# Rotary exchange of 16-row blocks: eight small DMAs in place of a permutation product

**Profile.** One profiled execution on the slowest core, in us unless ns is written; L12 is line 12 of the kernel. 1 busy time (PEld: TensorE's weight loads), 2 busy tenths in 40 slices (PEclk: granted clock), 3 DMA queues, 4 the chain that ended last, 5 costly groups with the idle time before them and its releaser, 6 DMA issues.

```text
span 2586.5 us, 32804 instructions
## 1 busy us (share of the span) xinstructions
PE 2510.2 (97%) x12818; PEld 2103.8 (81%) x12818; DVE 1618.7 (63%) x2541; ACT 1217.1 (47%) x1856; POOL 1135.5 (44%) x759
## 2 busy tenths in 40 slices
PE   5999999999999999999999999999999999999998
PEld 3788898877888888878788888888888888888886
DVE  7564998487555656675833366666776777754343
ACT  4343888344444443332533345544666666642132
POOL 0322544428787773444487334224332223325233
PEclk9999999999999999999999999999999999999999
DMA  6134001322221226553333322212111111157442
GB/s 274 66 108 145 1 1 66 114 79 93 90 82 74 90 102 238 185 175 106 109 109 119 122 74 80 92 66 98 58 50 63 61 58 50 58 208 272 150 183 98
DMA packets 84458, 275.81 MB, mean 107 GB/s; under 512 B 9392, under 2 KB 9520, under 8 KB 84304
## 3 DMA queue, kind: packets, MB, share of 16 engines
q1 hardware_dynamic: 84304, 273.71, 29.9%
HBM read 219.54 MB, written 54.13 MB: 106 GB/s over the span
## 4 chain that ended last, share of the span: by engine, by line
PE 77%; DVE 11%; ACT 5%; DMA 2%; issue 2%; POOL 1%; SPq 1%; DVEq 0%; ACTq 0%; POOLq 0%
PE ps L614 11%; PE ps L616 11%; PE ps L615 11%; PE ps L985 7%; PE ps L987 7%; PE ps L986 7%; PE ps L848 5%; PE ps L825 4%; PE ps L1042 2%; PE ps L806 2%; PE ps L807 2%; DVE wf L3055 2%; PE ps L1044 2%; PE ps L1043 2%; DVE wr L2397 1%
## 5 line engine op out<-in xcount | busy, mean ns | idle before, releaser
L3386 POOL TENSOR_TENSOR hl<-raw,hl 128x1024 fp32r<-128x1024 f32 x161 | 405.4, 2520 | 919.9 <-ACT hl L1401 919.7
L614 PE MATMUL ps<-ht,hl 128*128 128x512 f32 x1552 | 627.7, 404 | 16.6 <-DVE ht L2446 9.5
L616 PE MATMUL ps<-ht,hl 128*128 128x512 f32 x1552 | 608.3, 392 | 0.0
L615 PE MATMUL ps<-ht,hl 128*128 128x512 f32 x1552 | 607.4, 391 | 0.0
L614 PEld LDWEIGHTS ps<-ht,hl 128*128 128x128 f32 x1552 | 293.2, 189 | 78.1 <-DVE ht L2446 9.6
L616 PEld LDWEIGHTS ps<-ht,hl 128*128 128x128 f32 x1552 | 292.6, 189 | 63.8
L615 PEld LDWEIGHTS ps<-ht,hl 128*128 128x128 f32 x1552 | 293.3, 189 | 55.9 <-issue 1.4
L3462 POOL TENSOR_SCALAR wf<-wf,st 128x1024 f32<-128x1024 f32 (+1 forms) x192 | 168.9, 879 | 315.7 <-DVE st L2586 315.6
L1401 ACT ACTIVATE hl<-raw 128x1024 fp32r<-128x1024 f32 x163 | 171.5, 1054 | 176.1 <-PE ps L1044 67.0
L2386 DVE TENSOR_TENSOR ps<-ps,wf 128x512 f32<-128x512 f32 x116 | 80.8, 697 | 152.1 <-PE ps L987 151.9
L2600 DVE TENSOR_TENSOR wr<-ps,wr 128x512 fp32r<-128x512 f32 x192 | 101.0, 554 | 89.8 <-ACT wr L1657 87.3
(11 more groups left out here) (286 smaller groups left out, 5313.0 us busy)
## 6 DMA issues: line engine op xcount, KB each, us to landing
raw<-in_wst SPq DMA_DIRECT2D x243, 512.0 KB, 3.5
wf<-scratch_rows SPq DMA_DIRECT2D x32, 512.0 KB, 5.4
scratch_g<-wf SPq DMA_DIRECT2D x22, 512.0 KB, 2.6
wf<-scratch_g SPq DMA_DIRECT2D x44, 256.0 KB, 4.3
wf<-in_xT SPq DMA_DIRECT2D x16, 512.0 KB, 7.6
htf<-in_wst SPq DMA_DIRECT2D x16, 512.0 KB, 15.4
scratch_ys<-wr SPq DMA_DIRECT2D x16, 512.0 KB, 4.6
ht<-scratch_ys SPq DMA_DIRECT2D x32, 256.0 KB, 5.8
```

The source lines that it names most:

```text
L614: self.op.matmul(out, wh, xh[:, c], start=(j == 0), stop=False)
L615: self.op.matmul(out, wh, xl[:, c], start=False, stop=False)
L616: t = self.op.matmul(out, wl, xh[:, c], start=False, stop=(j == kt - 1))
L3386: self.op.tensor_tensor(K.hl[:, u * 2048 + 1024:u * 2048 + 2048], K.raw[:, i % 3 * 1024:(i % 3 + 1) * 1024], hi.bitcast(F32), ALU.subtract ...
```

**Old kernel.**

- Time, median of 3 runs: 2590.92 us (2589.76 to 2591.01)
- Profiled execution, its span: 2586.5 us
- PE (TensorE matmul) busy: 2510.2 us, 97%
- DVE (VectorE) busy: 1618.7 us, 63%
- ACT (ScalarE) busy: 1217.1 us, 47%
- POOL (GpSimd) busy: 1135.5 us, 44%
- Share of TensorE in the chain that ended last: 77%
- DMA queue q1, share of 16 engines' span: 29.9%
- Sum and norm on VectorE (L2488, L2491), third tail: 1.21 and 1.22 us
- Weight copy on ScalarE (L1401), mean of one: 1054 ns

**Task.**

```python
def rmsnorm(x, g):
    xf = x.astype(jnp.float32)
    y = xf * lax.rsqrt(jnp.mean(xf * xf, axis=-1, keepdims=True) + EPS)
    return (y * g.astype(jnp.float32)).astype(x.dtype)

def rotate_half(a):
    a1, a2 = jnp.split(a, 2, axis=-1)
    return jnp.concatenate([-a2, a1], axis=-1)

def apply_axial_rope(x, cos, sin):
    xr, xc = jnp.split(x, 2, axis=-1)
    rot = jnp.concatenate([rotate_half(xr), rotate_half(xc)], axis=-1)
    return x * cos + rot * sin

# first_block, SEQ 1024, D_MODEL 1024, 8 query heads and 2 key heads of 64
proj = h @ w_in[l]
q, k, v, z = jnp.split(proj, [...], axis=-1)
q = rmsnorm(q.reshape(B, S, N_Q_HEADS, HEAD_DIM), g_q[l])
k = rmsnorm(k.reshape(B, S, N_KV_HEADS, HEAD_DIM), g_k[l])
q = apply_axial_rope(q, cos, sin)
k = apply_axial_rope(k, cos, sin)
attn = block_attention(q, k, v)
```

**Patch.** The permutation product and its matrix are gone. ScalarE, after the square root of the tail, issues eight DMAs of 16 rows x 4 KB that copy the scaled rows, with neighbouring blocks exchanged, into the tile that held the squares; one semaphore counts them. The minus sign of rotate_half is put into the sine table. The sine product reads that tile in place of PSUM and writes it in place; it stands in the third part of the tail on VectorE, and in the second before. The cosine product, which overwrites the scaled rows, still waits for the exchange.

```diff
@@ -719,18 +719,10 @@
         self.attention = self.attend1()
 
         def qk_tail(p, n):
-            y, s = 18 + 2 * (p % 2), 19 + 2 * (p % 2)
+            s = 19 + 2 * (p % 2)
             self.empties(p % 2, ("square", n), ("scaled", n))
             yield
             self.sums([s], [("square", n)], 2, 2, ("in", n))
-            self.consts()
-            self.wait_ge(*K.at("scaled", n))
-            for h in (0, 1):
-                self.bank_free(6 + h)
-                t = self.op.matmul(K.bank(6 + h), K.c_perm, K.w(y)[:, HALF[h]], start=True,
-                                   stop=True)
-            t.then_inc(*self.done("rotated", n))
-            self.empties(3, ("sined", n))
             yield
             self.spread(22, 2, ("in", n), [("normed", n)])
             yield
@@ -1532,6 +1524,15 @@
             self.op.activation(K.wrr(tiles[hh])[o, :], K.wrr(tiles[hh])[a, :], ACT.Copy
                                ).then_inc(*self.done("stackhi2", *key, hh))
 
+    def exchange(self, y, s, u, n):
+
+        K = self.K
+        self.wait_ge(*K.at("scaled", n))
+        for b in range(8):
+            to, of = 16 * b, 16 * (b ^ 1)
+            self.op.dma_start(s[to:to + 16, :], y[of:of + 16, :]
+                              ).then_inc(*self.lands("rotated%d" % u, "rotated", n))
+
     def stack_values(self, pair, tiles, key):
         K = self.K
         ps = v3(K.ps[pair][:, :])
@@ -1557,6 +1558,7 @@
                                K.p("gk")).then_inc(*self.done("scaled", n))
             yield
             self.sqrt(2, 2, 1.0 if n < 4 else 1.0 / 64, K.eps64 if n < 4 else K.eps, ("in", n))
+            self.exchange(y, s, p % 2, n)
             yield
             self.wait_ge(*K.at("normed", n))
             if n < 4:
@@ -2479,10 +2481,10 @@
             if n:
                 self.wait_ge(*K.at("spread", ("in", n - 1), 1))
             self.copy_out(16, 2, 22, ("in", n))
+            yield
             self.wait_ge(*K.at("rotated", n))
             self.wait_ge(*K.at("rope", 1))
-            self.op.tensor_tensor(s, K.ps[3][:, :], SIN, ALU.mult).then_inc(*self.done("sined", n))
-            yield
+            self.op.tensor_tensor(s, s, SIN, ALU.mult).then_inc(*self.done("sined", n))
             self.wait_ge(*K.at("sined", n))
             self.wait_ge(*K.at("cosined", n))
             self.op.tensor_tensor(y, y, s, ALU.add).then_inc(*self.done("rot", n))
...
-    rope = np.stack([np.cos(ang), np.sin(ang)]).astype(f)
+    sign = np.where(i % 32 < 16, -1.0, 1.0)[:, None]
+    rope = np.stack([np.cos(ang), sign * np.sin(ang)]).astype(f)
```

More of the change, by code:

```diff
@@ L136, in small @@
             return t
-        self.cst = small("cst", 7 * 128)
+        self.cst = small("cst", 6 * 128)
         self.par = small("par", NPAR)
@@ L149, in __init__ @@
         self.sm_of = {}
-        self.c_id, self.c_one, self.c_bd, self.c_perm, self.c_last, self.c_mask, self.mask01 = (
-            self.cst[:, 128 * i:128 * i + 128] for i in range(7))
+        self.c_id, self.c_one, self.c_bd, self.c_last, self.c_mask, self.mask01 = (
+            self.cst[:, 128 * i:128 * i + 128] for i in range(6))
         self.eps, self.eps64, self.onev = (self.rcol[:, j:j + 1] for j in range(3))
@@ L4326, in constants @@
     i = np.arange(128)
-    cst = np.zeros((7, 128, 128), f)
+    cst = np.zeros((6, 128, 128), f)
     cst[0] = np.eye(128)
@@ L4330, in constants @@
     cst[2] = (i[:, None] // 64 == i[None, :] // 64)
[L4331 to L4339, removed]
+    cst[3, 127, :] = 1.0
+    cst[4] = (i[:, None] >= i[None, :])
+    cst[5] = (i[:, None] <= i[None, :])
+    cst = np.ascontiguousarray(cst.transpose(1, 0, 2).reshape(128, 768))
     t = np.arange(1024)
```

**After the run.** Change in run time: +1.4%.

With the change the kernel takes 2627.90 us (median; 2621.60 to 2628.83) against 2590.34 us before: a ratio of 1.0142, 95% interval 1.0130 to 1.0154. That is 37.6 us slower; 12 us slower was forecast, and the time lies outside the stated range of 2585 to 2612 us.

A forecast was written before the change was run, and what follows sets the result against it. TensorE was taken to bound the kernel where the change acts; 4 us for the first tail plus 4 x 2 us for later ones, 12 us less some recovery, plus possible slow matmuls, gave 2602 us, range 2585 to 2612.

The forecast's parts named there:

- way to the other side: ScalarE's exchange copies: issuing costs only about 0.1 us each, exchange back within about 3 us, time about 2586 us; faster 0.13.
- up to 9 us of TensorE's time: Permutation product taken off TensorE in five tails: some 1.8 us net of overlap each, 9 us at most.
- 1.8 us early: TensorE, without the permutation product, wants the next square at 115.8, but it ends near 119.5: 3.7 us idle.
- the sum 4 + 4 x 2 = 12 us: Stalls before TensorE's sums: about 4 us from the first tail, about 2 us from each of four later tails.
- The exchange: Eight copies after the square root: 3.4 us of issuing on ScalarE, the last landing near 110.4.
- The cosine product: Product behind the exchange in each tail, put at 2.4 us, ahead of sum and norm.
- The sums behind each stall: Slow matmuls on TensorE behind each new idle stretch, which can add 1 to 4 us.
- The first tail's 4 us: The second tail's sums already wait for the first tail's norm, so the whole lengthening, about 4 us, is stall.
- The recovery that the prediction granted to the last tail: Some unquantified time regained in the last tail, because its next sums stand at a later step.

**Why the prediction was wrong in size and right in direction.**

The prediction said: TensorE saves little; the exchange by eight DMAs comes back later than the permutation product did; norm, stack copies, weight copy and square stand behind it; and so TensorE waits for the next tile's square and for the first tail's norm, 12 us in all. The loss measured 37.6 us. The direction and the mechanism were right.

**The main cause of the measured 37.6 us is the longer dependent path of each tail through the exchange, which ends in TensorE's next sums.** The cosine product used to start 1.9 us after the square root started; with the change it starts 7.5 us after it in the third tail and 9.7 us after it in the fifth. With one DMA of the same bytes in place of eight, which leaves the blocks unexchanged, the kernel took 2600.38 us against 2627.90. In the traces, the time from the first tail's square root to the sixth's grew by 35.8 us with the change (76.41 to 112.21), and 25.4 us of that are gone with the one DMA. With the same eight copies issued at the same place and nothing dependent on them, the kernel before took 2585.14 us beside its own 2588.10 us (beside the change it had taken 2590.34, so a difference from 2627.90 below can be 2 to 3 us too large). So neither holding ScalarE for 5 us nor moving the 2.62 MB costs anything by itself; the loss comes from what waits for the last copy. The prediction's way to the other side, an issue of 0.1 us, falls as well: one took 0.61 us.

**The saved product was worth nothing here.** The prediction counted up to 9 us of TensorE's time and let TensorE arrive 1.8 us early. Sixty idle passes, three times what the change removed, added where TensorE waits, cost nothing (2622.23 us, not more than the change). TensorE was 97% busy before, and without a gap from 116 to 147 us; but in the changed kernel the tails decide when it may start its next sums, and less TensorE work is only a longer wait.

**The step that failed is the size of the terms in the sum 4 + 4 x 2 = 12 us**: 4 us for the first tail, about 2 us for each later one. The five intervals from one tail's square root to the next one's grew by 7.2, 5.2, 6.0, 8.0 and 9.4 us. In the third tail, from which the prediction worked, 1.9 us were forecast and 6.0 measured; the 4.1 us between them are three terms, 4.0 us in sum:

- The exchange was put at 6.2 us from the start of the square root to the start of the cosine product, from a 16-row DMA alone (0.42 us of issue, 2.5 us to landing). It took 7.5 us: an issue took 0.61 us and not 0.42, so the eighth began 4.4 us after the square root did, where the prediction had put 3.4 us for all eight, and its copy landed 3.0 us after it began and not 2.5. 1.3 us more. In the last two query and key tails that landing took 5.0 and 5.2 us, and the exchange 9.5 and 9.7 us. SyncE's weight loads run at the same time: from the square root to the landing the DMA engines moved 78 GB/s in the second tail (6.7 us long), 187 in the third (7.4 us), 201 and 194 in the fourth and fifth (9.4 and 9.6 us). No run took the loads away, so that they slow the landing is not shown.
- The cosine product was put at 2.4 us. It took 3.4, because now it starts together with the sine product. 1.0 us more.
- The sums behind each stall were put at 1 to 4 us of extra time for the whole stage. They took 3.6 us instead of 1.9 in every one of the five tails behind a stall, and stand on the path themselves: 1.7 us each in the later ones (the second tail's sums were slow before as well). The granted clock shows it. With TensorE kept busy through the wait they ran in 1.95 us in three tails, and the five intervals became 6.1 us shorter.

The first tail's 4 us fell short by the first two terms: the exchange took 8.1 us there, where 6.2 were put, and the cosine product 3.4 instead of 2.4. Its norm ended 16.1 us after its square root and not 9.0 as before.

The sums of the third, fourth and fifth tail in the stretches of the changed kernel (from and to, length, busy times of each engine in the order PE, PEld, DVE, ACT, POOL, then the granted clock, DMA share and GB/s), below a stretch of five microseconds ahead of them, which shows the tile's own matmuls:

```profile
100.00:105.00 5.00, 5.00 (x27) 4.07 (x25) 1.80 (x2) 0.00 (x0) 3.43 (x1) 1.00 0.02 4
110.20:113.60 3.40, 3.40 (x16) 3.40 (x17) 1.60 (x3) 1.06 (x1) 0.00 (x0) 0.50 0.26 46
131.60:135.00 3.40, 3.40 (x17) 3.40 (x17) 2.66 (x2) 0.85 (x1) 1.57 (x1) 0.50 0.22 49
154.90:158.30 3.40, 3.40 (x17) 3.40 (x17) 2.66 (x2) 0.86 (x1) 1.57 (x1) 0.50 0.21 64
```

The clock is 1.00, that is 2.4 GHz, in the first stretch, and 0.50, 1.2 GHz, during the sums that follow 5.0, 4.5 and 5.2 us of idling. It stays at 0.50 for the first of the tile's matmuls behind the sums too (from 113.6 to 116.3 and from 158.2 to 164.3 us, 0.63 us each instead of 0.39); these are not on the chain from one square root to the next.

The two products that start together, in the changed kernel's timeline:

```profile
121.22 1.23 DVE L2487 TENSOR_TENSOR wf<-wf 128x1024 f32<-128x1024 f32 x1 [5.01 <-DMA wf<-wf]
121.33 3.37 POOL L3438 TENSOR_TENSOR wf<-wf 128x1024 f32<-128x1024 f32 x1 [17.01 <-DMA wf<-wf]
```

and in the kernel before, in its fourth tail:

```profile
121.34 1.23 DVE L2484 TENSOR_TENSOR wf<-ps,wf 128x1024 f32<-128x1024 f32 x1 [0.54 <-PE ps L730]
...
121.45 2.41 POOL L3436 TENSOR_TENSOR wf<-wf 128x1024 f32<-128x1024 f32 x1 [3.49 <-PE ps L730]
```

The sine product used to read PSUM, and beside it the cosine product took 2.41 us. Now it reads two tiles of SBUF, and the cosine product on GpSimd takes 3.37 us, 1.0 us more, where the sine product still runs for 1.1 us of it. The Trainium skill, SBUF — State Buffer, section "Who interferes with whom", states that a VectorE instruction with two SBUF inputs and a GpSimd instruction that reads SBUF block each other, the later one waiting for the whole of the earlier. An estimate by that rule is 1.1 + 2.4 = 3.5 us; the trace, with 3.37 us, is near it. With the cosine product in a tile of its own, where it neither waits for the exchange nor runs beside its tail's sine product, the kernel took 2613.47 us, 14.4 us less.

**The recovery that the prediction granted to the last tail did not come.** It argued that the sums of the sixth tile, the one behind the keys, stand at a later step. But behind the keys ScalarE has four stack copies instead of two and then a table load, and TensorE had waited there for 1.1 us before; there was no slack. The interval grew by 9.4 us, the most of all:

```profile
174.07 2.14 ACT L1518 ACTIVATE wr<-wf 64x1024 fp32r<-64x1024 f32 x2 [15.38 <-DVE wf L2493]
176.23 2.13 ACT L1524 ACTIVATE wr<-wr 64x1024 fp32r<-64x1024 f32 x2
178.39 1.06 ACT L1393 ACTIVATE hl<-raw 128x1024 fp32r<-128x1024 f32 x1
179.46 1.28 ACT L1584 ACT_TABLE_LOAD   x1
```

**The lateness reaches TensorE by more than one way.** The prediction named two, the bank that the norm frees (first tail) and ScalarE's order (later tails), and both were seen: 11.1 us of waiting, and 14.7 us in the third to fifth tail with 7.7 us more behind the keys. Moving the stack copies behind the next square gave back only 8 us (2619.88 us), as the bank then held all five sums. Moving the sums to another bank as well gave 25.6 us (2602.33 us), and then VectorE's order held the spread of the norm, 15.7 us in three waits. Neither edit of the order, nor both together, freed TensorE; with one DMA, which shortens the path, the kernel was as fast as with both (2600.38 us).

**What stays open:** with one DMA 10.4 us of the five intervals' 35.8 remain. In that kernel the copy still lands 3.1 to 5.2 us after its issue, and the cosine product still takes 3.4 us; no run took both away. The cause of the 6.4 us by which the changed kernel falls back behind the sixth square root, most of it far from the change, is open too.

**What to carry to other kernels.**

Price an exchange by DMA as a path: the issues ahead of the last one times the time of one, plus the landing of the last counted from the start of its issue, plus whatever was made to wait for it, and compare it with the slack of the stage it stands in, not with the time it saves on the busiest engine. When a result moves from PSUM to SBUF, look at who else reads SBUF at that moment; and when a stall comes before short matmuls that are themselves on the path, add their time at the lower clock. Where several in-order engines carry one pipeline, look for every way by which a late result holds the next stage before moving one instruction.

**What the runs showed of the hardware.**

- DMAs of 16 rows x 4 KB, issued by ScalarE in a row, took it 0.61 us each (the first of a row 0.51, eight in 5.0 us); one of 128 rows x 4 KB took 0.47 us. So eight times fewer rows did not make an issue cheaper. The Trainium skill, DMA: Bandwidth & Descriptors, section "Rules for kernel authors", advises one 128-partition transfer over two to disjoint halves, because they share the same DMA engines; the runs agree that one is better than eight, but here the larger part is the issuing (4.4 us of the third tail's 7.5 us until the cosine product starts), which that rule does not name.
- After idle times of TensorE of 4.5 to 11.1 us the sums of 16 short matmuls took 3.57 us, at a granted clock of 0.50 (1.2 GHz), against 1.84 to 1.95 us without such a stall; after 1.74 and 2.04 us idle, in the kernel with one DMA, they took 1.95 us at 1.00 (2.4 GHz). In between, the idle time before them alone did not decide it: 3.54 us after 2.20 us idle in the kernel before, but 1.92 us after 2.90 us in the one with the stack copies moved behind the next square. The mean granted clock from 100 to 190 us of the changed kernel was between 0.75 and 0.83 in its four parts; before, it was 1.00 from 100 to 147 us.
- A VectorE product that reads two tiles of SBUF and a GpSimd product that reads SBUF got in each other's way where they overlapped: GpSimd's cosine product took 3.37 us instead of 2.41 us, and VectorE's sum, started 0.15 us behind a GpSimd product of 2.40 us in the kernel before, took 3.33 us instead of 1.23 us. With the sine product reading PSUM, the cosine product started 0.11 us behind it and took its usual 2.41 us.
